# Head sums in two banks, channel factors applied to the weights, gates before values, and fillings at the end

### What does this kernel compute?

```python
def rmsnorm(x, g):
    return x * rsqrt(mean(x * x, axis=-1) + 1e-6) * g
# layer 0
z = gelu(s5_states(rmsnorm(h, g[0])) + skip) @ w_glu          # 1024 x 2048
mix = z[..., :D] * sigmoid(z[..., D:])                        # value, gate
h = h + rmsnorm(mix, g[1])
f_in = rmsnorm(h, g[2])
f = (silu(f_in @ w1) * (f_in @ w3)) @ w2                      # D_FF 2816
h = h + rmsnorm(f, g[3])
# layer 1: 8 heads of 128; with 256 tokens the attention is plain causal
k, v = split(rmsnorm(h, kv_norm) @ w_kv);  q = rmsnorm(h, g[0]) @ w_q
o = softmax(causal(rope(q) @ rope(k).T * 128 ** -0.5)) @ v
h = h + rmsnorm(o @ w_o, g[1])
# top 2 of 8 experts, each a SwiGLU of width 3584
h = h + rmsnorm(moe_swiglu(rmsnorm(h, g[2]), router, bias, w1, w3, w2), g[3])
```

### What was edited?

In the gated unit the gate's columns come before the value's, and the squares of the result are taken after the table of the root is loaded. The channel factors of the feed-forward's norm are multiplied into the `w1` and `w3` pieces, and the copy of the turned `x` with its factors goes away, so that `xT` is split directly from PSUM. In attention the sum of head k goes to bank k % 2 and no longer waits for the split of the sum before it but for the one before that; low parts of the pieces O0, O0+1 and O0+2 are made after later turns, and the high part of O0+2 after all turns. In the last expert and its combination, fillings of 7, 6 and 4 products are put ahead of three waits of TensorE.

```diff
@@ -71,7 +71,7 @@
-GLU_ORDER = [(kind, n, k) for n in range(NT) for kind in ("value", "gate") for k in range(2)]
+GLU_ORDER = [(kind, n, k) for n in range(NT) for kind in ("gate", "value") for k in range(2)]
 FFN_ORDER = swiglu_pieces(FULL + 1, True)
@@ -323,6 +323,9 @@
+            if FFN0 <= n < K0:
+                kind, _, k = FFN_ORDER[n - FFN0]
+                return None if kind == "w2" else gcol[:, 2, 4 * k:4 * k + 4]
             if not K0 <= n < O0:
@@ -561,12 +564,8 @@
                         at = (slice(None), slice(4 * half, 4 * half + 4), slice(t * P, (t + 1) * P))
-                        if name == "ffn":
-                            act.wait_ge(sem("ffn_v"), 2 * t + half + 1)
-                            high_of(tmpT[at], xT[0][at], "ffn_high")
-                        else:
-                            act.wait_ge(sem("k_in_transposed"), 2 * t + half + 1)
-                            high_of(turned_half(t, half), xT[0][at], "k_in_high")
+                        act.wait_ge(sem(name + "_transposed"), 2 * t + half + 1)
+                        high_of(turned_half(t, half), xT[0][at], name + "_high")
                     act.wait_ge(sem(added), t + 1)
@@ -689,27 +688,23 @@
                     high_of(g_half[h][:, 2 * pair:2 * pair + 2, :], xT[0][:, kt, :], "g_high")
+            act.wait_ge(sem("const_in"), 64)
             pieces.upto(GLU0 + SPLIT)
             for n in range(NT):
-                pieces.upto(4 * n + 3 + SPLIT)
+                pieces.upto(GLU0 + 4 * n + 1 + SPLIT)
+                used(GLU0 + 4 * n + 1)
                 for t in range(NT):
-                    if n == NT - 1 and t == 0:
-                        act.wait_ge(sem("glu_first"), 1)
-                    else:
-                        used(4 * n + 3)
                     if n >= 1:
                         act.wait_ge(sem("glu_out"), NT * (n - 1) + t + 1)
-                    nc.scalar.activation(gate_sb[t], ps[:, 4 * n + 2 + t, :], ACT.Sigmoid)\
+                    nc.scalar.activation(gate_sb[t], ps[:, 4 * n + t, :], ACT.Sigmoid)\
                         .then_inc(sem("glu_sig"), 1)
-                    if n == NT - 1 and t == 0:
-                        act.wait_ge(sem("glu_out"), NT * n + 1)
-                        square_of(mix_rows[0], 0)
             load_root_table()
-            root_of(0)
-            act.wait_ge(sem("glu_out"), NT * NT)
-            square_of(mix_rows[1], 1)
-            root_of(1)
+            pieces.upto(FFN0 + SPLIT - 1)
+            for t in range(NT):
+                act.wait_ge(sem("glu_out"), NT * (NT - 1) + t + 1)
+                square_of(mix_rows[t], t)
+                root_of(t)
             high_by_tile("ffn", "added_0")
@@ -717,7 +712,6 @@
             load_root_table()
-            act.wait_ge(sem("const_in"), 64)
             pieces.upto(K0 + 1)
@@ -767,7 +761,7 @@
                     act.wait_ge(sem("o_made"), j - 1)
-                    high_of(ps[:, 1, 0:S], xT[0][:, j - 2, :], "o_high")
+                    high_of(ps[:, j % 2, 0:S], xT[0][:, j - 2, :], "o_high")
                 if 0 <= j < HEADS:
@@ -798,13 +792,10 @@
             turn(2)
-            turn(3)
             values(1)
-            turn(4)
-            turn(5)
+            for j in range(3, HEADS + 2):
+                turn(j)
             pieces.upto(O0 + SPLIT)
-            for j in range(6, HEADS + 2):
-                turn(j)
@@ -1092,6 +1083,7 @@
                        ALU.subtract).then_inc(sem("gT_ready"), 1)
+            dve.wait_ge(sem("const_in"), 64)
             pieces.upto(GLU0 + SPLIT)
@@ -1110,24 +1102,22 @@
-            def copy_half(name, gains, t, half):
-                dve.wait_ge(sem(name + "_transposed"), 2 * t + half + 1)
-                TT(tmpT[half_tile(t, half)], ps[:, 2 + 2 * t + half, :].rearrange("p (k s) -> p k s", k=4),
-                   bcast_last(gains[:, 4 * half:4 * half + 4], P), ALU.mult).then_inc(sem(name + "_v"), 1)
             def low_half(name, t, half):
...
                 at = half_tile(t, half)
-                TT(xT[1][at], tmpT[at] if name == "ffn" else turned_half(t, half), xT[0][at].bitcast(F32),
+                TT(xT[1][at], turned_half(t, half), xT[0][at].bitcast(F32),
                    ALU.subtract).then_inc(sem(name + "_xT"), 1)
...
                     dve.wait_ge(sem("glu_sig"), NT * n + t + 1)
-                    TT(mix[:, t, n * BK:(n + 1) * BK], ps[:, 4 * n + t, :], gate_sb[t], ALU.mult)\
+                    if n == NT - 1 and t == 0:
+                        dve.wait_ge(sem("glu_first"), 1)
+                    else:
+                        used(GLU0 + 4 * n + 3)
+                    TT(mix[:, t, n * BK:(n + 1) * BK], ps[:, 4 * n + 2 + t, :], gate_sb[t], ALU.mult)\
                         .then_inc(sem("glu_out"), 1)
@@ -1140,24 +1130,19 @@
-            def rest_of_hand_over(name, gains, roots, added, second=None):
-                for half in range(2 if gains is not None else 0):
-                    copy_half(name, gains, 0, half)
+            def rest_of_hand_over(name, roots, added, second=None):
                 low_half(name, 0, 0)
...
                 low_half(name, 0, 1)
-                for half in range(2 if gains is not None else 0):
-                    copy_half(name, gains, 1, half)
                 for half in range(2):
...
-            dve.wait_ge(sem("const_in"), 64)
             add_to_x(0, 0, "added_0")
-            rest_of_hand_over("ffn", gcol[:, 2, :], 0, "added_0")
+            rest_of_hand_over("ffn", 0, "added_0")
             pieces.upto(FFN0 + SPLIT)
@@ -1175,7 +1160,7 @@
             add_to_x(0, NT, "added_1")
-            rest_of_hand_over("k_in", None, NT, "added_1", product_rows(6))
+            rest_of_hand_over("k_in", NT, "added_1", product_rows(6))
             pieces.upto(K0 + SPLIT)
@@ -1234,7 +1219,7 @@
                     dve.wait_ge(sem("o_high"), j - 1)
-                    TT(xT[1][:, j - 2, :], ps[:, 1, 0:S], xT[0][:, j - 2, :].bitcast(F32), ALU.subtract)\
+                    TT(xT[1][:, j - 2, :], ps[:, j % 2, 0:S], xT[0][:, j - 2, :].bitcast(F32), ALU.subtract)\
                         .then_inc(sem("oT_ready"), 1)
@@ -1247,15 +1232,14 @@
             turn(-1)
-            pieces.upto(O0 + 1)
             turn(0)
             turn(1)
+            pieces.upto(O0 + 1)
+            turn(2)
             pieces.upto(O0 + 2)
-            for j in range(2, 6):
+            for j in range(3, HEADS + 2):
                 turn(j)
             pieces.upto(O0 + SPLIT)
-            for j in range(6, HEADS + 2):
-                turn(j)
             pieces.upto(MOE0 + 1)
@@ -1657,12 +1641,12 @@
                     pe.wait_ge(sem("probT_ready"), k + 1)
-                    if k >= 1:
-                        pe.wait_ge(sem("oT_ready"), k)
+                    if k >= 2:
+                        pe.wait_ge(sem("oT_ready"), k - 1)
                     cols = slice(k * DH, (k + 1) * DH)
-                    mm(ps[:, 1, 0:P], v[:, 0, cols], probT[k % 2][:, 0, :], start=True, stop=True)
-                    mm(ps[:, 1, P:S], v[:, 0, cols], probT[k % 2][:, 1, :], start=True, stop=False)
-                    mm(ps[:, 1, P:S], v[:, 1, cols], probT[k % 2][:, 2, :], start=False, stop=True)\
+                    mm(ps[:, k % 2, 0:P], v[:, 0, cols], probT[k % 2][:, 0, :], start=True, stop=True)
+                    mm(ps[:, k % 2, P:S], v[:, 0, cols], probT[k % 2][:, 1, :], start=True, stop=False)
+                    mm(ps[:, k % 2, P:S], v[:, 1, cols], probT[k % 2][:, 2, :], start=False, stop=True)\
                         .then_inc(sem("o_made"), 1)
@@ -1719,6 +1703,7 @@
                 turn(j)
+            pe.wait_ge(sem("oT_ready"), HEADS - 1)
             up_tile(0, 1, O0, 0).then_inc(sem("used"), 1)
@@ -1824,10 +1809,14 @@
                 pe.wait_ge(sem("gate_ready"), after(base, UNITS - 1, blocks - 1, blocks))
-                if not last:
+                if last:
+                    keep_busy(0, 7)
+                else:
                     gather_half(i + 1, 0, 0)
                 turn_hidden(base, UNITS - 1, blocks)
-                if not last:
+                if last:
+                    keep_busy(0, 6)
+                else:
                     gather_half(i + 1, 0, 1)
@@ -1839,8 +1828,9 @@
-            def combine(i, blocks, order=(0, 2, 1, 3)):
+            def combine(i, blocks, order=(0, 2, 1, 3), fill=0):
+                keep_busy(0, fill)
                 pe.wait_ge(sem("placedT_ready"), i + 1)
@@ -1860,7 +1850,7 @@
             by_blocks(pe, E - 1, lambda i, blocks: rest(i, blocks, last=True))
-            by_blocks(pe, E - 1, lambda i, blocks: combine(i, blocks, order=range(4)))
+            by_blocks(pe, E - 1, lambda i, blocks: combine(i, blocks, range(4), 4))

```

### What did one profiled run look like?

How to read it: one execution, slowest core, us unless ns; L and a number is a source line. 1 busy time by engine, 2 the same in 40 slices (tenths; PEclk the granted TensorE clock), 3 DMA queues, 4 the chain that set the end, 5 groups by cost and what they waited for, 6 DMA issues and landing times.

```text
span 1641.7 us, 21022 instructions
## 1 busy us (share of the span) xinstructions
PE 1550.9 (94%) x8052; PEld 1285.2 (78%) x8053; DVE 1212.1 (74%) x1000; ACT 984.3 (60%) x824; POOL 10.8 (1%) x52
## 2 busy tenths in 40 slices
PE   1779999989889999999999999999999999999996
PEld 1657888878778888888888888888888888888884
DVE  8975554567545444447888888888888888888885
ACT  7444543456544344346776776776776776776774
POOL 1000000000000000000000000000000000000000
PEclk9999999999989999999999999999999999999998
DMA  5158455545333556556998998998998998998990
GB/s 126 34 182 312 148 193 186 197 148 190 119 115 105 179 179 196 188 179 239 367 381 308 370 372 312 380 369 308 377 377 304 373 378 310 366 368 324 367 379 37
DMA packets 189477, 424.38 MB, mean 259 GB/s; under 512 B 14017, under 2 KB 19265, under 8 KB 189249
## 3 DMA queue, kind: packets, MB, share of 16 engines
q1 hardware_dynamic: 188688, 420.94, 73.0%
q0 software_dynamic: 720, 2.62, 0.5%
HBM read 418.82 MB, written 1.05 MB: 256 GB/s over the span
## 4 chain that ended last, share of the span: by engine, by line
PE 88%; DVE 6%; ACT 4%; issue 1%; SPq 1%; DMA 0%; DVEq 0%; ACTq 0%
PE ps L1394 27%; PE ps L1396 27%; PE ps L1395 26%; PE ps L1426 2%; PE ps L1850 1%; PE ps L1774 1%; DVE s_prod L1001 1%; ACT high L549 1%; DVE low L1043 1%; SPq L381 1%; DVE s_ca L1007 0%; PE ps L1476 0%; DVE s_wint L1006 0%; DVE s_ca L1005 0%; ACT s_toep L633 0%
## 5 line engine op out<-in xcount | busy, mean ns | idle before, releaser
L1043 DVE TENSOR_TENSOR low<-raw,high 128x2048 fp32r<-128x2048 f32 x381 | 870.1, 2292 | 292.8 <-ACT high L549 292.8
L549 ACT ACTIVATE high<-raw 128x2048 fp32r<-128x2048 f32 x381 | 730.3, 1917 | 327.6 <-PE ps L1396 308.0
L1394 PE MATMUL ps<-high,xT_hi 128*128 128x512 f32 x1376 | 545.2, 396 | 6.6 <-DVE xT_lo L1093 2.1
L1396 PE MATMUL ps<-high,xT_lo 128*128 128x512 f32 x1376 | 537.5, 391 | 0.0
L1395 PE MATMUL ps<-low,xT_hi 128*128 128x512 f32 x1376 | 536.7, 390 | 0.0
L1394 PEld LDWEIGHTS ps<-high,xT_hi 128*128 128x128 f32 x1376 | 259.2, 188 | 62.3 <-issue 6.3
L1396 PEld LDWEIGHTS ps<-high,xT_lo 128*128 128x128 f32 x1376 | 258.9, 188 | 55.2
L1395 PEld LDWEIGHTS ps<-low,xT_hi 128*128 128x128 f32 x1376 | 259.3, 188 | 51.6
L1394 PE MATMUL ps<-high,hidT_hi 128*128 128x512 f32 x592 | 232.6, 393 | 2.6 <-DVE hidT_lo L1068 2.6
L1395 PE MATMUL ps<-low,hidT_hi 128*128 128x512 f32 x592 | 231.4, 391 | 0.0
L1396 PE MATMUL ps<-high,hidT_lo 128*128 128x512 f32 x592 | 231.4, 391 | 0.0
(11 more groups left out here) (304 smaller groups left out, 858.9 us busy)
## 6 DMA issues: line engine op xcount, KB each, us to landing
raw<-in_moe_w SPq DMA_DIRECT2D x336, 1024.0 KB, 5.5
raw<-in_ffn_w SPq DMA_DIRECT2D x31, 1024.0 KB, 5.1
raw<-in_s_w_glu SPq DMA_DIRECT2D x8, 1024.0 KB, 11.1
raw<-in_w_kv SPq DMA_DIRECT2D x8, 1024.0 KB, 5.0
raw<-in_w_q SPq DMA_DIRECT2D x4, 1024.0 KB, 5.0
raw<-in_w_o SPq DMA_DIRECT2D x4, 1024.0 KB, 5.0
s_bc<-in_bc SPq DMA_DIRECT2D x1, 2048.0 KB, 11.7
raw<-in_ffn_w SPq DMA_DIRECT2D x4, 512.0 KB, 4.5
```

Source lines behind the costliest of these rows:

```text
L549: last = nc.scalar.activation(high[:, n % SPLIT, :], raw[:, n % RING, :], ACT.Copy)
L1043: last = TT(low[:, n % SPLIT, :], raw[:, n % RING, :], high[:, n % SPLIT, :].bitcast(F32), ALU.subtract)
L1394: mm(out, left[0], right[0], start=first, stop=False)
L1396: return mm(out, left[1], right[0], start=False, stop=last)
```

### What were the times without the change?

| | us |
|---|---|
| median of 3 runs (range) | 1639.52 (1639.05 to 1641.31) |
| the profiled execution, its span | 1643.84, 1641.7 |
| PE, DVE, ACT busy | 1550.9 (94%), 1212.1 (74%), 984.3 (60%) |
| `make_high`, one instruction for a piece (L549), mean | 1.917 |
| `make_low`, one instruction for a piece (L1043), mean | 2.292 |
| a 128x512 product in steady state, start to start | 0.23 |
| PE idle for the low part of a head's sum (L1663), six times | 6.7 |
| PE idle for a weight piece's low part (L1394 <- L1043), once, at 185 us | 1.2 |
| PE busy from 425 to 445, from 445 to 452 (granted clock 1.00 in both) | 17.26 of 20, 5.12 of 7 |
| the last expert's down products from 1620.07 to 1625.19, start to start (granted clock of 1610 to 1642: 0.79) | 0.43 |

### Faster or slower?

| | before | after |
|---|---|---|
| median of 4 runs (range), us | 1639.87 (1639.05 to 1641.31) | 1630.55 (1629.42 to 1630.99) |
| the profiled execution, its span | 1643.84, 1641.7 | 1630.99, 1628.8 |

A forecast was written before the change was run, and what follows sets the result against it. TensorE was taken to bound the kernel (busy for 94% of the span), though not where the change acts. Terms of -8 - 2.8 + 1.4 = -9.4 us, a little less for returning waits, gave 1631 us, range 1626.5 to 1636.

The forecast's parts named there:

- Attention, forecast -8 us: Attention heads: moving a weight piece's split behind the heads and a second bank remove idle time and low clock, -8 us.
- the idle time: Attention, 425 to 462 us: TensorE idle for 9 us, of which 5 us were taken as removed.
- The clock's term: Attention, behind the waits: 5 us lost to the lower clock, of which 3 us were expected back.
- Feed-forward, forecast +1.4 us: Feed-forward: dearer factored splits, mostly hidden except before the first outputs, against a shorter hand-over; +1.4 us taken.
- the 0.7 us: Feed-forward hand-over: dropping the channel copies takes 0.7 us away.
- the gates first gain nothing: Gated unit: gate-first order gains nothing, because VectorE's low part ends last before the gated product.
- End, forecast -2.8 us: Last expert: if fillings hold the clock, 14 down products take 0.23 us instead of 0.43, -2.8 us; fillings end before their waits.
- The rival: Feed-forward: factored parts on the path for all 22 pieces, 24 us against 11 gained, about 1652 us; chance of slower 0.03.

### Why was the prediction right, and where its terms were off?

The forecast was 1631 us and the kernel takes 1630.55. The main cause of the gain is the attention stage: with its changes alone the kernel took 1630.04 us against 1641.14. The other parts partly cancel, 2.8 us lost in the feed-forward and 1.75 won at the end. That the total came within 0.5 us is in part luck. By the medians all three terms were off, the gain in attention too small, the gain at the end and the loss in the feed-forward too favourable, and the sum hid it. The times of the single parts have intervals that just hold the forecast terms (7.7 to 13.1 us won for attention, 0.3 to 3.4 won for the end, 1.0 to 4.3 lost for the feed-forward); which step was off is read from the traces.

*Attention, forecast -8 us, measured -11.1.* The forecast was that waits of TensorE between heads shrink by 5 us and that 3 us of low clock behind them come back. The mechanism was right: weight pieces' splits in the midst of the heads, a chain through one bank behind them, and the low clock that followed. With the splits moved and nothing else the kernel took 1632.23 us against 1641.14, 8.9 us less; with the second bank alone 1635.79 against 1640.28, 4.5 us less. The step that was mis-sized is the idle time. Of 9 us of it, 5 were taken as removed, since a head's loop of ScalarE and VectorE (2.9 us) stays longer than TensorE's work (2.2 us). The loop stays, 2.9 us a head in the trace after, but the waits don't: three heads' sums follow each other at 2.1 us, the last four at 0.9 to 1.0, and the lag of the loop is gathered in one wait of 1.64 us. From the first scores to the first expert TensorE was idle for 9.72 us and is now for 2.35, so 7.4 us went. The clock's term was nearer: for the same number of products TensorE was busy 3.4 to 5.0 us less than in three further executions with the old attention, and 6.5 us less than in the profiled execution of before. 7.4 and 3.4 to 5.0 make 10.8 to 12.4, around the 11.1 measured.

What the forecast called VectorE's 2.29 us in the midst of the heads held that engine for 5.1 us, because it first waited 2.79 us for ScalarE's high part of the piece. After the change two low parts of 2.28 us are still made between heads, each with its high part long ready, and TensorE is busy for 20.00 of the 20 us around them. This is a reading of the traces; the three low parts and the one high part that were moved were not taken apart.

*Feed-forward, forecast +1.4 us, measured +2.8 (1643.93 against 1641.14), and 3.5 by the two traces.* The forecast was 0.7 us saved in the hand-over by the dropped channel copies, a longer wait for an early weight piece, and nothing for the rest; its sum to 1.4 was not written out. That the factored parts cost nothing in the steady state and lengthen the wait before the fourth piece held: 1.24 us became 2.56, 1.3 us more, about the 1.1 us (0.64 and 0.45) by which one piece's parts are dearer. Two things failed. First, the 0.7 us are saved but don't reach TensorE's products, which start 1.0 us later. From the first turned half of `x` to its low part it is 1.33 us instead of 2.08. Against that, a factored low part keeps VectorE so that the gated product starts at 158.77 instead of 157.59, and `x` is added 0.7 us later; turning `x` took 0.3 us longer to its first half, at a lower clock; and the filling behind it, 1.92 us in both traces, now ends 0.85 us after the low part of `x` is ready, where it ended 0.15 us after it. Second, the longer wait before the fourth piece was in this execution followed by the lower clock (0.89 over 15 us, 1.65 us lost), a term that I had taken in for attention and left out here.

With the factors alone the kernel took 1645.08 against 1640.28, so it is the factors that cost, and not the gates' new place. The forecast said that the gates first gain nothing, because VectorE's low part ends last before the gated product. That holds for the first of two gated products; the second waited 0.51 us for its gate, and with the gates first it does not. The times don't show whether it is worth more: 4.8 us lost without and 2.8 with the gates first, in overlapping intervals.

Splitting one instruction in four and multiplying the factor in costs 2.74 us against 2.29 on VectorE, 0.15 us for each further instruction, and 2.56 against 1.92 on ScalarE, 0.21 for each. The amount of data is the same. The Trainium skill, page "VectorE: DVE Perf Modes", section "The TRN2 errata — SBUF-src ops pay a fixed extra latency per instruction", has a fixed cost per instruction on both engines, and for a float32 `tensor_tensor` add a time of (N+151)/0.96 ns; its 151 cycles make an estimate of 0.16 us. The 0.15 us measured on VectorE agree with it.

*End, forecast -2.8 us, measured -1.75, 2.5 by the two traces.* The forecast was that fillings ahead of three waits of the last expert keep the clock up for 14 products at 0.20 us each. For the down products that held: in the traces they gain 2.7 us, starting 0.23 us apart instead of 0.43. But the three fillings were treated as free. The one ahead of the combination is not: it holds TensorE 0.42 us after the turned placement (`placedT`) is ready, and the way to the combination takes 1.99 us instead of 1.63.

*The rival* was that the factored parts sit on TensorE's path for all 22 pieces, 24 us. After the change TensorE is busy for 150.00 of the 150 us from 200 to 350; no piece in that stretch is waited for.

The profiled execution of before was no typical one, 1643.84 us against a median of 1639.87. From the first scores to the first expert it took 92.3 us, and 89.0 to 90.7 in three further executions with the old attention, with a higher granted clock and nearly the same idle time. These 1.6 to 3.3 us are between about half and nearly all of the 3.6 us between the 12.9 us of the traces and the 9.3 of the times.

### What carries over to other kernels?

Before a long operation is put between short dependent steps, ask which engine it blocks and for how long, its wait for its own input included: a 2.29 us split held VectorE for 5.1 us, and TensorE's wait behind it also brought its clock down. Of two changes to the same stretch, removed idle time may add up where a low clock that both remove does not: here 3.5 and 4.5 us of idle time made 7.4, while 4.5 and 8.9 us in the times made 11.1 (their intervals don't exclude a plain sum). A filling pays only where it ends before its wait does; when a change shortens what the filling bridges, shorten the filling too.

### What did the runs show of the hardware?

The granted clock behind a wait is not the same each time. After a wait of 2.55 us for the feed-forward's fourth weight piece, with the same products behind it, it was 0.89 over 185 to 200 us in two executions and 1.00 in a third; behind the heads the same code had 0.74 twice and 0.83 twice over 20 us. The Trainium skill, page "TensorE: Matmul & The Clock Gate", section "What's actually happening", says that the number of products at the low clock at a kernel's start differs from run to run of one kernel; the traces here show such a spread behind waits in mid-kernel. With the splits moved and one bank kept, waits of 0.70, 0.69 and 1.02 us within 5 us left the clock at 1.00. The four executions of the old attention stage took 89.0 to 92.3 us, so a single trace can be some 3 us from another in what such waits cost.
